# Where the norm ahead of the second feed-forward stage is computed in a two-layer hybrid decoder

**Trace summary.** How to read it: one execution, slowest core, us unless ns; L and a number is a source line. 1 busy time by engine, 2 the same in 40 slices (tenths; PEclk the granted TensorE clock), 3 DMA queues, 4 the chain that set the end, 5 groups by cost and what they waited for, 6 DMA issues and landing times.

```text
span 3015.4 us, 41266 instructions; the slowest of 8 cores (3002.2 to 3015.4 us)
## 1 busy us (share of the span) xinstructions
PE 2639.7 (88%) x14600; PEld 1255.6 (42%) x14600; DVE 1380.9 (46%) x2461; ACT 834.8 (28%) x1422; POOL 255.6 (8%) x390
## 2 busy tenths in 40 slices
PE   3999999898367699999999999998954858999997
PEld 1344444444123344444444444444421324444443
DVE  1344232667468624423253334256674774333426
ACT  2301102455166520110231110134534652011013
POOL 0000000033211100000000000002331110000000
PEclk8999999999588799999999999999977979999998
DMA  8132032000600223203212112120034004220103
GB/s 183 33 57 50 1 64 43 5 1 26 147 3 1 37 47 57 50 2 63 43 22 43 32 32 43 22 47 1 8 94 73 1 2 78 43 46 18 25 11 116
DMA packets 35510, 125.56 MB, mean 42 GB/s; under 512 B 8432, under 2 KB 8816, under 8 KB 27632
## 3 DMA queue, kind: packets, MB, share of 16 engines
q0 software_dynamic: 15552, 86.66, 16.7%
q1 hardware_dynamic: 19760, 36.27, 3.9%
HBM read 191.60 MB, written 17.98 MB: 70 GB/s over the span
## 4 chain that ended last, share of the span: by engine, by line
PE 74%; DVE 10%; DMA 6%; issue 5%; ACT 4%; POOL 1%; DVEq 0%; SPq 0%; ACTq 0%; POOLq 0%
PE ps L453 21%; PE ps L458 21%; PE ps L477 21%; PE ps L523 4%; DMA oCT<-s_F 3%; DMA x<-xT 2%; DVE l_xc L1391 2%; PE ps L549 2%; DVE xn L1100 2%; PE ps L393 1%; PE ps L715 1%; PE ps L675 1%; DMA l_xes<-scv 1%; ACT l_tmp L1009 1%; PE ps L495 1%
## 5 line engine op out<-in xcount | busy, mean ns | idle before, releaser
L453 PE MATMUL ps<-xn,r 128*128 128x512 bf16 (+1 forms) x3520 | 710.1, 345 | 18.0 <-DVE xn L1100 15.3
L1123 DVE TENSOR_TENSOR f_h<-f_sg,ps 128x512 bf16<-128x512 f32 (+1 forms) x440 | 262.2, 597 | 990.4 <-PE ps L458 932.4
L458 PE MATMUL ps<-xn,r 128*128 128x512 bf16 (+1 forms) x3520 | 707.0, 344 | 0.0
L477 PE MATMUL ps<-f_h,f_r 128*128 128x512 bf16 (+1 forms) x3520 | 638.9, 344 | 1.9 <-DVE x L1135 1.9
L804 ACT ACTIVATE f_sg<-ps 128x512 f32<-128x512 f32 (+1 forms) x440 | 230.7, 525 | 1458.3 <-PE ps L453 1444.4
L1135 DVE SCALAR_TENSOR_TENSOR x<-ps,x 128x512 f32<-128x512 f32 (+1 forms) x640 | 376.2, 599 | 243.7 <-PE ps L477 225.6
L453 PEld LDWEIGHTS ps<-xn,r 128*128 128x128 bf16 x3520 | 306.8, 99 | 354.8 <-issue 26.8
L458 PEld LDWEIGHTS ps<-xn,r 128*128 128x128 bf16 x3520 | 307.1, 98 | 334.9 <-issue 4.5
L477 PEld LDWEIGHTS ps<-f_h,f_r 128*128 128x128 bf16 x3520 | 302.3, 98 | 335.0 <-issue 2.7
L1100 DVE SCALAR_TENSOR_TENSOR xn<-x,vec,rs 128x512 bf16<-128x512 f32 (+1 forms) x240 | 145.5, 652 | 50.4 <-ACT rs L780 50.4
L523 PE MATMUL ps<-xn,r 128*128 128x512 bf16 (+1 forms) x640 | 136.9, 371 | 34.1 <-DVE h_vw L1243 22.7
(11 more groups left out here) (168 smaller groups left out, 1865.2 us busy)
## 6 DMA issues: line engine op xcount, KB each, us to landing
r<-wgu POOLq DMA_DIRECT2D x44, 1024.0 KB, 15.0
f_r<-wdn POOLq DMA_DIRECT2D x44, 512.0 KB, 8.5
x<-xT SPq DMA_DIRECT2D x4, 2048.0 KB, 18.0
r<-win POOLq DMA_DIRECT2D x8, 1024.0 KB, 15.8
s_F<-sCT SPq DMA_DIRECT2D x16, 512.0 KB, 4.7
oCT<-s_F SPq DMA_DIRECT2D x16, 512.0 KB, 5.7
yT<-x SPq DMA_DIRECT2D x4, 2048.0 KB, 8.0
r<-wlr POOLq DMA_DIRECT2D x4, 1024.0 KB, 15.8
```

The source lines that it names most:

```text
L453: i = pe.e.matmul(pg[:, 0:n], lhsT=wt[:, kc, jj * 128:(jj + 1) * 128], rhs=xn[:, kc, c0:c0 + n], start=(kc == 0), stop=(kc == NKC - 1))
L458: i = pe.e.matmul(pu[:, 0:n], lhsT=wt[:, kc, 256 + jj * 128:256 + (jj + 1) * 128], rhs=xn[:, kc, c0:c0 + n], start=(kc == 0), stop=(kc == ...
L477: i = pe.e.matmul(pt[:, 0:n], lhsT=wt[:, jl % 2, m * 128:(m + 1) * 128], rhs=hg[:, jl, c0:c0 + n], start=(jl == 0), stop=(jl == nj - 1))
L1123: dve.e.tensor_tensor(out=hg[:, jl, c0:c0 + n], in0=sg[u % 2][:, 0:n], in1=ps[(b0 + 2 * u + 1) % 7][:, 0:n], op=ALU.mult).then_inc(dve.don ...
```

**Timings so far.**

| what | value |
|---|---|
| times of three runs | 3014.44, 3121.63, 3350.33 us, median 3121.63 us |
| the profiled execution's own time | 3016.49 us |
| its span, slowest core | 3015.4 us (all cores 3002.2 to 3015.4) |
| granted TensorE clock, by core | 0.934 to 0.937 |
| TensorE busy | 2639.7 us, 88% |
| VectorE busy | 1380.9 us, 46% |
| ScalarE busy | 834.8 us, 28% |
| GpSimd busy | 255.6 us, 8% |
| the chain that ended last | TensorE 74%, VectorE 10%, DMA 6%, no visible wait 5%, ScalarE 4% |

**Task.**

```python
def rmsnorm(x, g):
    return x * lax.rsqrt(jnp.mean(x * x, axis=-1, keepdims=True) + EPS) * g

def swiglu(x, w_gate, w_up, w_down):
    return (jax.nn.silu(x @ w_gate) * (x @ w_up)) @ w_down

for l in range(DEPTH):                                   # 2 layers, D_MODEL 1024, D_FF 2816
    x = x + 0.5 * swiglu(rmsnorm(x, g_ff1[l]), ...)      # first feed-forward stage
    mix, new_st = mixer(rmsnorm(x, g_mix[l]), W, l, st)  # 4 mLSTM heads, and the RG-LRU recurrence
    x = x + mix
    x = x + 0.5 * swiglu(rmsnorm(x, g_ff2[l]), ...)      # second feed-forward stage
y = rmsnorm(x, g_final)
```

**Patch.** In the recurrence the norm is taken out of the steps of tiles 2 and 3, and the last step (t = 4) norms tile 0 where it normed tile 2. Tiles 1 to 4 are normed inside the first group of the feed-forward stage, by the code that the first stage of layer 0 uses: for the tile ti, the square of tile ti+1 stands ahead of the first Silu, its sum behind the second unit's matmuls, its root behind the third Silu, and its eight multiplies, two at a time, behind the gated products of units 2 to 5. `leads` picks that code. The sum of tile 0 has a PSUM bank of the recurrence's rotation, the others bank 7.

```diff
     def norm_bank(key, ti):
-        return turn(key[0], "nmm", ti) if key[1] == 1 and ti < 3 else ps[7]
+        return turn(key[0], "nmm", ti) if key[1] == 1 and ti == 0 else ps[7]
@@ pe_norm
-        if key[1] == 1 and ti < 3:
+        if key[1] == 1 and ti == 0:
             pe.wait_ge(*bank_freed(key[0], "nmm", ti))
-        elif ti > 0 and (key[1] != 1 or ti > 3):
+        elif ti > (1 if key[1] == 1 else 0):
             pe.wait_ge(act.done, act.at("nln", key, ti - 1))
@@ leads(l, f)
-        return (l, f) == (0, 0)
+        return f == 1 or l == 0
@@ pe_ffn, act_ffn, dve_ffn: tile 0 ahead of the groups
-        if leads(l, f):
+        if (l, f) == (0, 0):
@@ pe_lru
-            if 2 <= t < NTL:
-                pe_norm((l, 1), t - 2)
+            if t == NTL - 1:
+                pe_norm((l, 1), 0)
@@ act_lru
-            if t >= 2:
-                act_square((l, 1), t - 2)
+            if t == NTL - 1:
+                act_square((l, 1), 0)
...
-                if cc == 1 and t >= 2:
-                    act_root((l, 1), t - 2)
+                if cc == 1 and t == NTL - 1:
+                    act_root((l, 1), 0)
...
-        for t in (3, 4):
-            act_square((l, 1), t)
-            act_root((l, 1), t)
@@ dve_lru
-            if t >= 2:
+            if t == NTL - 1:
                 for kc in range(NKC):
-                    dve_norm((l, 1), t - 2, kc)
+                    dve_norm((l, 1), 0, kc)
...
-        dve.wait_ge(dve.done, dve.n)
-        for t in (3, 4):
-            for kc in range(NKC):
-                dve_norm((l, 1), t, kc)
```

**Effect.** Run time stayed within half a per cent, up by 0.29%.

The kernel with the change took 3026.64 us in the median of 9 runs (3021.2 at best; before 3014.44 at best). Run against run it is slower by 0.29%: ratio 1.0029, 95% interval 1.0017 to 1.0041, or 5 to 12 us of 3015. The profiled execution took 3025.38 us (before 3016.49). The times above 3050 us, here and in the experiments, are executions in which the cores of one die or of both ran at a lower granted clock, and they are left out of every ratio.

A forecast was written before the change was run, and what follows sets the result against it. VectorE's chain was taken to bound the recurrence, TensorE the feed-forward stage. Gain of 12.2 us against cost of 12.8 us a layer made one microsecond slower over two layers: 3015 us predicted beside 3016 profiled, range 2992 to 3125.

The forecast's parts named there:

- gain and cost cancelling: Whole kernel: 12.2 us gained and 12.8 us lost a layer, over two layers 0.6 x 2, one microsecond slower.
- Gain in the recurrence: Recurrence, VectorE's chain: two norm groups of 5.38 us and two idles of 0.75 us go, 12.2 us a layer.
- The large square of 3.6 us: Recurrence: it runs while ScalarE waits for the gates anyway, so removing it brings nothing.
- The tail: End of the recurrence: one norm group stays; in layer 0 the wait for the small store stays 12.73 us.
- Cost in the first group: Feed-forward stage, TensorE the limit: added sums, waits between tiles and slower matmuls cost 12.8 us a layer.
- clock term: Feed-forward stage: two groups of matmuls behind the first wait take 2.65 us in place of 1.73; 1 us put.
- 3.5 for two sums: Feed-forward stage: TensorE also gets the sums of squares of tiles 1 and 2, each 1.73 us.
- 8.3 for four waits: Feed-forward tile boundaries: TensorE waits 2.25 us three times and about 1.5 us for the last tile.
- stages outside the change put at nothing: The change acts at two places of each layer, recurrence and feed-forward stage; other stages get no term.
- The rival named for the other side: Shorter recurrence gaps also raise TensorE's clock there and feed-forward waits are half as long: some 3003 us.

**Why the prediction had most terms nearly right and missed the loss.**

Forecast was no change, gain and cost cancelling: the sum came out one microsecond slower, and the time written down, 3015 us, one below the profiled 3016 of before. Measured was a loss of 0.29% [0.17%, 0.41%], about 9 us (3026.64 us in the median).

**The main cause, stated outright:** the first group of the second feed-forward stage (the gate and up matmuls of its first six units), where TensorE is the limit, grew by 13.9 us a layer (88.4 to 102.3), while the recurrence gave back 11.4 and 12.2 us. Of the 13.9 us, 10.5 are waits of TensorE at the tile boundaries and the matmuls at 1.2 GHz behind them: with the eight norm multiplies finished one unit earlier and nothing else altered, the group took 91.8 us and a core's median span fell from 3018.7 to 2998.2 us, beside 3009.1 before (run against run a ratio of 0.9962 to before, [0.992, 1.0004]).

**Gain in the recurrence: right.** Said were 12.2 us a layer, from two groups of multiplies of 5.38 us and two idles of 0.75 us. Measured were 11.4 and 12.2. The large square of 3.6 us was said to bring nothing, and nothing more came.

**The tail: right, nearly.** The wait for the small store at the end of layer 0's recurrence was to stay 12.73 us. From its issue to the first gate matmul it took 12.3 to 13.4 us before, and 12.3 to 12.5 on six cores after, 14.5 on the two others.

**Cost in the first group: right in kind, 1.1 us too small by its clock term.** Said were 12.8 us: 3.5 for two sums, 8.3 for four waits, 1 for the clock. Measured were 13.9: 3.45 for the sums, 3 x 2.25 + 1.36 = 8.1 for the waits, and so 2.3 for the matmuls behind the waits. The prediction read from the program's first stage that two sets of matmuls behind a wait take 2.65 us in place of 1.73, and put 1 us for it. That is the time of each set, and two times 0.92 is 1.84 us. The sets of that stage, behind its first and its second wait:

```profile
82.64 2.63 PE ps L453 x8
85.27 2.67 PE ps L458 x8
...
109.20 1.89 PE ps L453 x8
111.09 1.73 PE ps L458 x8
```

The changed group shows the same on a core at 102.3 us: 1.8 us behind one of the three waits, and some 0.15 behind each of the others and the short one, together 2.3. So its own rows gave the term at over twice what it put.

**The steps that failed: the clock term, and stages outside the change put at nothing.** The sum put gain and cost 0.6 us apart a layer; they were 2.5 and 1.7 us apart, because 1.1 us a layer was missing in the cost and 0.8 in layer 0's gain. That makes 4.2 us for two layers in place of 1.2. The other part of the 9.6 us by which a core's median span grew is 4.5 us in the heads of layer 1, which the sum left out without a reason, and 1.1 us in the heads of layer 0, which is that stage's scatter. Even with the clock term as its own row gives it the sum would have said some 4 us and not 9. With the change in layer 1 alone the kernel was at 1.0014 [0.9993, 1.0035], with layer 0 alone at 1.0012 [0.9997, 1.0026]: each half alone is within its uncertainty of no change.

**What was not in the sum: 4.5 us in the heads of layer 1**, a stage that the change does not touch. They took 255.8 us in place of 251.3; 250.2 with the change in layer 1 alone, 254.1 with it in layer 0 alone, 251.8 with the recurrence as changed and the norms of the first group left out. About half has a shown cause: the change puts two more instructions into VectorE's program, so that a pause of 0.46 us at a fixed place of its stream lands on the chain of one chunk, and TensorE's clock drops to 1.2 GHz for 6.8 us some 174 us into the stage. Two idle semaphore waits added to the kernel before, with no norm moved, gave the same pause on all 8 cores, the same drop of the clock on seven and heads of 254.1 us. With the same two waits in the changed kernel the pause was gone, and the heads took 254.4 us, 1.4 less. The other half, some 2 us in the transfers of the sampled state, stayed with the pause gone. It was there in each of the four kernels that norm inside layer 0's first group (39.7 to 40.7 us from first store to last) and in none of the four others (36.7 to 38.5); its cause is open.

**The rival named for the other side**, a higher clock in the recurrence and waits half as long, came to nothing. The mean granted clock of the recurrence did rise, from 0.81 to 0.82 in layer 0 and 0.83 in layer 1, but the stage shrank by no more than VectorE's terms. The waits were 2.25 us, as in the stage they were read from.

**What to carry to other kernels.**

Side work may be moved from a stage where its engine is the limit into one where another engine is. What counted here is when its last piece is ready: two multiplies behind the last product of a tile cost TensorE 2.25 us each time and up to 1.8 us of lower clock behind it, while the same multiplies one unit earlier cost nothing. If the same schedule already runs elsewhere in the program, its boundary waits can be read there and should be taken away before it is copied. Where two sums of 12 us are set against each other, forecast a sign only if both are known to better than their difference, and leave room for stages that aren't in the sum: here one of them moved by 4.5 us.

**What the hardware showed that was not expected.**

VectorE pauses at fixed places of its instruction stream. Counted in its recorded instructions and semaphore events, the start behind number 187, 315, 699, 955, 1083, 1467, 3643, 3771 and 4155 comes 0.42 to 0.46 us after a semaphore event that otherwise needs 0.07 us, in the kernel before and in the changed one alike; in the changed one also the start behind 4027. All are 187 plus a multiple of 128. Of the 83 to 90 starts of either kernel that come 0.38 to 0.46 us behind such an event (cores 0, 3 and 4), 18 to 21 lie at these places, and at no other remainder of 128 more than three. Where the engine is busy with a long instruction or waits anyway, nothing is seen of it. This looks like the loading of the next block of instructions; no run shows what it is. The Trainium skill's page "Advanced Engine Details and Errata" (ISA Cache) gives a line of the cache as 256 instructions. The distance measured here is 128; whether the two belong together no run shows.

A stretch of 6.8 us at 1.2 GHz hung on 0.35 us. In the heads of layer 1, TensorE's wait ahead of one set of small matmuls (L523, 80 columns) was 1.10 us before and 1.45 us after on all 8 cores, with the same work around it. Two added waits in the kernel before, which moved no norm, made it 1.45 us and brought the drop on seven cores. The clock can drop near this place without the pause too: the eighth core did, ahead of it, and three cores of the changed kernel when the pause was gone.
